# Samples' V and I from the raw weight blocks in column groups, squares added on VectorE, one load moved ahead, in a hybrid decoder layer

## The chip, the cores and the metric

The kernel is one launch on the 8 cores of one Trainium2 chip. There is no exchange between cores: core c takes positions 128 c to 128 c + 127 of the prompt as its own, reads the whole prompt for keys, values and the recurrence, and takes sample c with its paged cache. The metric is the time in microseconds (us) of the slowest core.

## What is computed

One layer of a hybrid decoder. An adaLN modulation of a pre-RMSNorm feeds one input projection, whose columns go to two groups of heads: an HGRN2 gated recurrence (group A, 4 heads of 128) and a differential attention (group B, 4 heads of 2 x 64, values of 128). Both outputs go through one output projection, a gate and the residual.

```python
mod = silu(c) @ w_ada + b_ada                     # shift, scale, gate
h = rms_norm(x, norm_w) * (1.0 + scale) + shift   # prompt: 1024 tokens, sample: 8 tokens a core
qa, fa, ia, ga, za, qb, kb, vb, zb = split(h @ w_in)       # nine sections of 512 columns
# group A: log forget gate from fa, scan over time, values ia, sigmoid(ga), RMSNorm, silu(za)
# group B: keys and values = 4096 paged tokens + own (samples), causal (prompt), values vb
out = concat([y_a, y_b]) @ w_out
x_new = x + gate * out
```

## The kernel before

**Tokens.** A core holds its tokens as 1032 columns: 896 of other cores (`PRE`, the "pre" tokens, seven tiles of 128, tile numbers 0 to 6), its own 128 (tile `NT` = 7), and its sample's 8 (tile `NT + 1`). The pre tokens arrive in two parts: the first 512 (`xA`, `x_first`) and the other 384 (`xB`, `x_second`).

**Units.** The work of TensorE (PE) is a hand-made list, `UNITS`, each with one of three `proj` banks of PSUM, and `steps` hung behind units by `schedule()`: `put(u, ...)` places a step behind unit u on every engine that has a part in it. Each engine runs its parts in this one order, and semaphores join them. The kinds of unit are:
- "own": a section's block of 128 columns for own and sample tokens, float32, 8 matmuls on the raw weight block (16 instructions, 136 columns each);
- "tok": two blocks (256 columns) of V or I for one tile of tokens, with tokens on the output's partitions. Weights and activations are split in a high and a low part (`Wh`, `Wl`, `hT`), so it takes 3 matmuls per 128 rows, 24 in all. Tile `NT + 1` is such a unit with 8 output partitions: four of them, two of V (section VB) and two of I (section IA);
- "pre": a block of K for 512 or 384 pre tokens; "all": a block of the forget gate F for 344 tokens; "early" and "late": the output projection.

**Step names used below.** `xa_sq`: ScalarE (ACT) squares the first tokens, and PE sums each of the 8 squares over channels with a matmul on ones (L1370), in the stage that loads `w_ada` and multiplies it (L1358). The sums' rsqrt is `rsx_ok`, which VectorE (DVE) needs to scale xA (L1019), after which it copies the modulation out of PSUM (L1022). `h_val`, `h_hi`, `h_lo`: the modulated tokens and their two parts, in 24 pieces. `split` r: ACT copies block r of `HEAVY` to `Wh` (L787), DVE subtracts it to `Wl` (L1079). `HEAVY` is V's four blocks, K's four, F's four, I's four, and only four stand in `Wh` and `Wl` at a time, so split 4 (K block 0) follows the last unit that uses V block 0. `score` c: 128 columns of the sample's scores against the cache (L1496); `turn_keys` (L1151) turns the next keys on DVE, `add_bias` (L1138) takes the scores out; `s_max` ends with two exponentials on ACT (L861). `s_turn` (L1512) and `s_value` (L1530): turned probabilities times cached values, four pairs of pages a step. GpSimd (POOL) issues the gathers of cached keys (L632) and values (L647); a value slot comes free when PE has used it, and between two value gathers POOL adds the causal mask to the bias (L660). `f_scan`, `f_turn`: the recurrence's running sums. `b_sum`, `b_out`: group B's norm. `o`, `o_sum`, `y`: group A's output for two heads at a time, with ACT's rsqrt at L724 and L725 and DVE's products at L1330 and L1331, behind which `ya_ok` lets the early units start.

**Loads.** SP issues weight blocks into four `raw` slots in the order of use (`LOADS`); a slot's next load waits for its last reader. V's blocks 0 to 2 have places of their own (`direct`). `x_second` is issued behind the load of own unit 3 (Q's last block).

Of the kernel before, what the change touches and what calls it, by code (L numbers as in the profile page):

```python
# [77 lines left out]
SMALL = 842  # L78
# [47 lines left out]
TOK_TILES = [NT + 1, NT] + list(range(NT))  # L126
# [7 lines left out]
def plan():  # L134
# [6 lines left out]
    units += [("tok", VB, 0, t) for t in (NT, NT + 1, 4, 5, 6)]  # L141
    units += [("tok", VB, 1, NT + 1), ("pre", KB, 0, 0), ("tok", VB, 1, NT), ("pre", KB, 0, 1), ("pre", KB, 1, 0)]
# [30 lines left out]
def schedule():  # L173
# [75 lines left out]
    put(f0 + 2, ("b_sum", 0))  # L249
# [3 lines left out]
    put(f0 + 5, ("b_out", 0))  # L253
# [4 lines left out]
    put(i0 + 2, ("ends", 0))  # L258
    put(i0 + 4, ("ends_turn", 0))
    for n in range(len(LEVELS)):  # L260
        put(i0 + 3 + n, ("lev_d", n))
        put(i0 + 4 + n, ("lev_m", n))
        put(i0 + 5 + n, ("lev_p", n))
    n = i0 + 5 + len(LEVELS)
    put(n, ("diag", 0))
    put(n + 1, ("window", 0))
    put(i0 + NT + 2, ("s_start", 0))
# [3 lines left out]
    e0 = i0 + 2 * (NT + 2)  # L271
# [46 lines left out]
def program(nc, stack, a, outs):  # L318
# [5 lines left out]
    def sem(name):  # L324
# [30 lines left out]
    silu_c, lo_t = take(KT_N, 32), take(2, OS)  # L355
    shf, amp, gate, badd = take(KT_N, 2), take(KT_N, 2), take(KT_N, 2), take(4)
# [93 lines left out]
             "tab_t tab_ok wa_used ada_t mod_ok modT_t lamd_ok lame_ok lbe_ok lbm_ok amp_ok idx_ok ho_dve ho_act "  # L450
# [40 lines left out]

    def half(g):
# [36 lines left out]
    def _(sp):  # L529
# [39 lines left out]
        for l in range(N_ADA, N_LOADS):  # L569
# [3 lines left out]
            if l == load_of("unit", 1):  # L573
                sp.wait_ge(s["sq_used"], KT_N)
                weights(direct[1], *HEAVY[1], direct_in[1])
            if l == load_of("unit", 3):
# [38 lines left out]
    def _(pool):  # L615
# [4 lines left out]
        def keys(n):  # L620
# [3 lines left out]
            elif n < KVR:  # L624
                pool.wait_ge(s["split_ok"], n + 1)
            elif n == KVR:

                pool.wait_ge(s["sq_used"], KT_N + 1)
# [1182 lines left out]
```

## Time and profile before

| | us |
|---|---|
| median of the runs | 433.23 (429.66 to 433.9, 3 runs) |
| the profiled execution | 435.02 |
| its span on the slowest core (core 3) | 433.2 |
| spans of the 8 cores | 422.9 to 433.2 |
| PE busy | 390.7 (90%) |
| weight loads of PE | 331.1 (76%) |
| DVE busy | 165.1 (38%) |
| ACT busy | 143.2 (33%) |
| POOL busy | 53.9 (12%) |
| data moved | 66.58 MB, mean 154 GB/s |

Time in the table's rows counts from the first instruction of the core. A row of the timeline gives start, length, engine, line, operation, output and input, count, and in brackets the idle time before it with what ended it. A float32 matmul is two instructions in the trace. PEclk is the granted clock of TensorE as a share of 2.4 GHz.

### The profile page before, as it was taken

To read this page: it belongs to the slowest core of one execution; us is meant where nothing else is said; L and a number is where in the kernel's file an instruction comes from. 1 tells how busy PE (TensorE), PEld (TensorE's weight loads), DVE (VectorE), ACT (ScalarE), POOL (GpSimd) and SP (SyncE) were. 2 spreads that over 40 slices of the span, in tenths; PEclk is the share of its full clock that TensorE was granted. 3 is DMA by queue.
4 is the path that set the end of the run, shared out by engine and by line. 5 is a ranking of instruction groups with operands and counts; after the bars stand their busy time and mean duration, and the time that the engine had idled before them with its cause. 6 is when DMAs were issued, how large, how long until landed. Compare 5 with 4: busy or idle time off the path is not lost.

```text
span 433.2 us, 7523 instructions; the slowest of 8 cores (422.9 to 433.2 us)
## 1 busy us (share of the span) xinstructions
PE 390.7 (90%) x3174; PEld 331.1 (76%) x3174; DVE 165.1 (38%) x403; ACT 143.2 (33%) x272; POOL 53.9 (12%) x67
## 2 busy tenths in 40 slices
PE   2569587898998899999999899999999899999996
PEld 0112187798887688897778789998889799899985
DVE  0110576796664401116434450025355636221014
ACT  2222244844100402122454442144676533211110
POOL 0000006232322136320202000000000000000001
PEclk9989967888888778888889999999999899999999
DMA  7997899986372528553322366741523000120162
GB/s 201 264 326 239 235 294 320 260 250 247 104 238 74 184 93 303 178 172 120 124 48 78 128 198 190 218 143 50 195 61 134 0 2 2 47 82 2 45 196 103
DMA packets 21754, 66.58 MB, mean 154 GB/s; under 512 B 4554, under 2 KB 5739, under 8 KB 21687
## 3 DMA queue, kind: packets, MB, share of 16 engines
q1 hardware_dynamic: 15256, 44.91, 33.4%
q0 software_dynamic: 5824, 21.04, 15.2%
q10 hardware_dynamic: 640, 0.15, 0.6%
q8 instruction: 25, 0.41, 0.4%
q14 instruction: 9, 0.07, 0.1%
HBM read 63.36 MB, written 2.72 MB: 153 GB/s over the span
## 4 chain that ended last, share of the span: by engine, by line
PE 58%; DVE 3%; ACT 3%; DMA 1%; issue 1%; DVEq 0%; ACTq 0%
PE proj L1455 8%; PE proj L1456 7%; PE proj L1457 7%; PE proj L1428 5%; PE proj L1447 5%; PE proj L1448 5%; PE proj L1449 5%; PE work L1530 2%; PE work L1573 2%; PE work L1594 2%; PE proj L1398 2%; PE work L1561 1%; PE work L1671 1%; DMA raw<-w_out 1%; PE work L1544 1%; PE work L1612 1%
## 5 line engine op out<-in xcount | busy, mean ns | idle before, releaser
L1447 PE MATMUL proj<-Wh,hT 128*128 128x256 f32 (+1 forms) x288 | 89.0, 309 | 0.0
L1448 PE MATMUL proj<-Wl,hT 128*128 128x256 f32 (+1 forms) x288 | 85.0, 295 | 0.0
L1449 PE MATMUL proj<-Wh,hT 128*128 128x256 f32 (+1 forms) x288 | 85.0, 295 | 0.0
L1455 PE MATMUL proj<-hT,Wh 128*128 128x344 f32 (+2 forms) x160 | 58.9, 368 | 1.3 <-DVE Wl L1079 1.3
L1447 PEld LDWEIGHTS proj<-Wh,hT 128*128 128x128 f32 (+1 forms) x288 | 56.3, 196 | 3.8 <-issue 2.4
L1448 PEld LDWEIGHTS proj<-Wl,hT 128*128 128x128 f32 (+1 forms) x288 | 56.4, 196 | 1.5 <-issue 0.5
L1449 PEld LDWEIGHTS proj<-Wh,hT 128*128 128x128 f32 (+1 forms) x288 | 56.1, 195 | 1.0
L1456 PE MATMUL proj<-hT,Wh 128*128 128x344 f32 (+2 forms) x160 | 56.4, 353 | 0.0
L1457 PE MATMUL proj<-hT,Wl 128*128 128x344 f32 (+2 forms) x160 | 56.2, 352 | 0.0
L1428 PE MATMUL proj<-hO,raw 128*128 128x136 f32 x384 | 51.9, 297 | 4.4 <-DMA raw<-w_in 3.0
L1428 PEld LDWEIGHTS proj<-hO,raw 128*128 128x128 f32 x384 | 50.0, 206 | 6.3 <-issue 6.1
L1455 PEld LDWEIGHTS proj<-hT,Wh 128*128 128x128 f32 x160 | 31.9, 200 | 9.6 <-issue 6.5
L833 ACT ACTIVATE region<-proj 128x256 f32<-128x256 f32 x32 | 12.2, 383 | 72.9 <-PE proj L1449 72.8
L1456 PEld LDWEIGHTS proj<-hT,Wh 128*128 128x128 f32 x160 | 32.0, 200 | 1.6 <-issue 0.3
L1457 PEld LDWEIGHTS proj<-hT,Wl 128*128 128x128 f32 x160 | 31.9, 200 | 1.6
L1358 PE MATMUL work<-raw,small 128*32 128x512 f32 x64 | 18.2, 771 | 16.4 <-DMA raw<-w_ada 8.8
L704 POOL DMA_DIRECT2D sp<-region x1 | 0.6, 574 | 195.5 <-DVE region L1337 195.5
L1358 PEld LDWEIGHTS work<-raw,small 128*32 128x32 f32 x64 | 2.5, 119 | 27.5 <-DMA raw<-w_ada 16.0
L1151 DVE STREAM_TRANSPOSE region<-region 128x1024 uint32<-128x1024 uint32 x16 | 19.0, 1224 | 9.7 <-PE work L1496 9.6
L1079 DVE TENSOR_TENSOR Wl<-raw,Wh 128x1024 fp32r<-128x1024 f32 x13 | 15.6, 1220 | 14.0 <-ACT Wh L787 14.0
L632 POOL DMA_INDIRECT region<-cache_k,idx x16 | 16.0, 998 | 34.0 <-DVE region L1151 23.5
L647 POOL DMA_INDIRECT region<-cache_v,idx x16 | 15.1, 944 | 38.5 <-PE work L1530 24.6
(234 smaller groups left out, 524.9 us busy)
## 6 DMA issues: line engine op xcount, KB each, us to landing
raw<-w_in SPq DMA_DIRECT2D x37, 512.0 KB, 5.0
raw<-w_ada SPq DMA_DIRECT2D x24, 512.0 KB, 5.1
raw<-w_out SPq DMA_DIRECT2D x8, 384.0 KB, 5.2
region<-x_first SPq DMA_DIRECT2D x4, 512.0 KB, 11.8
region<-up_scratch POOLq DMA_DIRECT2D x4, 448.0 KB
region<-w_in SPq DMA_DIRECT2D x3, 512.0 KB, 7.2
region<-x_second SPq DMA_DIRECT2D x4, 384.0 KB, 14.2
raw<-w_out SPq DMA_DIRECT2D x2, 512.0 KB, 4.8
```

Source lines behind the costliest of these rows:

```text
L632: pool.indirect_dma_start(out=key_slot(n), out_offset=None, in_=cache_k, in_offset=bass.IndirectOffsetOnAxis(ap=idx_k[:, n:n + 1], axis=0) ...
L647: pool.indirect_dma_start(out=flat(value_slot(n)), out_offset=None, in_=cache_v, in_offset=bass.IndirectOffsetOnAxis(ap=idx_v[:, n:n + 1], ...
L1079: tt(Wl[:, r % WS, :], weights_in(r)[0], Wh[:, r % WS, :].bitcast(F32), ALU.subtract).then_inc(s["split_ok"], 1)
L1151: nc.vector.transpose(KTs[:, (n % 2) * 2 * SEC:(n % 2 + 1) * 2 * SEC].bitcast(U32), key_slot(n).bitcast(U32)).then_inc(s["transposed"], 1)
L1358: ins = mm(W[32 * c:32 * c + 32, 2, :], silu_c[:, k, :], raw[:, l % RAW, (c % 2) * SEC:(c % 2 + 1) * SEC], start=(k == 0), stop=(k == KT_N ...
L1428: ins = mm(bank[:, 0:OS], w[:, k * P:(k + 1) * P], hO[:, k, :], start=(k == 0), stop=(k == KT_N - 1))
L1447: mm(out, hT[:, k, 0, tok], wh, start=(k == 0), stop=False)
L1448: mm(out, hT[:, k, 0, tok], wl, start=False, stop=False)
L1449: ins = mm(out, hT[:, k, 1, tok], wh, start=False, stop=(k == KT_N - 1))
L1455: mm(bank[:, 0:c1 - c0], wh, hT[:, k, 0, c0:c1], start=(k == 0), stop=False)
L1456: mm(bank[:, 0:c1 - c0], wh, hT[:, k, 1, c0:c1], start=False, stop=False)
L1457: ins = mm(bank[:, 0:c1 - c0], wl, hT[:, k, 0, c0:c1], start=False, stop=(k == KT_N - 1))
```

## The change

1. The four units of tile `NT + 1` are gone. In their place a step `vx_mm` r follows for each of the eight V and I blocks: 8 float32 matmuls of the 8 sample tokens (`hs`, a packed copy that ACT makes in `h_own`) on the raw weight block, 128 columns each, row block k into column group k % 4, so that four partial sums stand on partitions 0, 32, 64 and 96 of a bank. `vx_sum` adds them: one copy on ACT, three additions on DVE, all 8 x 512.
2. PE's sums of the first tokens' squares: DVE adds the eight squares as they come (`added`, 7 additions of 128 x 512), and PE does one matmul behind load 12. The bucket table's five matmuls come one load earlier.
3. Own K block 0 is loaded ahead of `x_second`: SP issues the second part's constants, direct block 2 and `x_second` only behind the load of unit 4.
4. With two units less, steps move: the score steps now stand behind tiles 7, 4, 5 and 6 of V, so `s_max` is followed at once by K block 0's first unit; the first turned probabilities stand behind that unit, `s_value` 0 one unit and `s_value` 1 one unit later than before (behind k0 + 1 and k0 + 3), `s_value` 2 and 3 where they were; `b_out` stands with `b_sum` behind F's third unit; the recurrence's tail stands one unit earlier against the first I unit, and the output projection two.
5. A raw slot of a V or I block comes free only when `vx_mm` has read it too.

```diff
-TOK_TILES = [NT + 1, NT] + list(range(NT))
+TOK_TILES = [NT] + list(range(NT))
...
-    units += [("tok", VB, 0, t) for t in (NT, NT + 1, 4, 5, 6)]
-    units += [("tok", VB, 1, NT + 1), ("pre", KB, 0, 0), ("tok", VB, 1, NT), ("pre", KB, 0, 1), ("pre", KB, 1, 0)]
+    units += [("tok", VB, 0, t) for t in (NT, 4, 5, 6)]
+    units += [("pre", KB, 0, 0), ("tok", VB, 1, NT), ("pre", KB, 0, 1), ("pre", KB, 1, 0)]
...
-    put(q0 + 2, ("split", 0))
-    put(q0 + 3, ("split", 1))
+    put(q0 + 2, ("split", 0), ("vx_mm", 0))
+    put(q0 + 3, ("split", 1), ("vx_mm", 1))
...
-    put(kb + 1, ("split", 2), ("qk_sq", 0))
+    put(kb + 1, ("split", 2), ("vx_mm", 2), ("qk_sq", 0))
...
+    put(kb + 3, ("vx_mm", 3))
+    put(va + 2, ("vx_sum", 0))
...
-    for u, (turned, at) in enumerate(((vr + 5, k0), (k0 + 1, k0 + 2), (k0 + 3, k0 + 4), (k0 + 5, k0 + 6))):
+    for u, (turned, at) in enumerate(((k0, k0 + 1), (k0 + 2, k0 + 3), (k0 + 3, k0 + 4), (k0 + 5, k0 + 6))):
...
-    put(f0 + 2, ("b_sum", 0))
+    put(f0 + 2, ("b_sum", 0), ("b_out", 0))
...
+    put(i0, ("vx_sum", 1))
+    put(i0 + 1, ("ends", 0))
...
+            if HEAVY[split][0] == IA:
+                put(i, ("vx_mm", split))
...
-            if l == load_of("unit", 3):
+            if l == load_of("unit", KB0):
...
+        for k in range(1, KT_N):
+            added(sqa, k, 0)
...
-            if l in (6, 8, 10, 12):
-                for k in (l - 6, l - 5):
-                    pe.wait_ge(s["sq_ok"], k + 1)
-                    mm(W[:, 1, :], ones, sqa[k % SQA], start=(k == 0), stop=(k == KT_N - 1)).then_inc(s["sq_used"], 1)
-            c = l - 8
+            if l == 12:
+                pe.wait_ge(s["sq_added"], KT_N - 1)
+                mm(W[:, 1, :], ones, sqa[0], start=True, stop=True).then_inc(s["sq_used"], 1)
+            c = l - 7
...
+        def vx_mm(r):
+
+            n, b = VX.index(r) // 4, HEAVY[r][1]
+            pe.wait_ge(*weights_in(r)[1:])
...
+            for k in range(KT_N):
+                g = 32 * (k % 4)
+                ins = mm(vx_bank(n)[g:g + QS, b * P:(b + 1) * P], hs[:, k, :], weights_in(r)[0][:, k * P:(k + 1) * P],
+                         start=(k < 4), stop=(k >= 4), skip_group_check=True)
+            ins.then_inc(s["vx_used"], 1)
```

Three places where the order on an engine changes. The first is ACT at the end of the scores. `Wh` is the high part of K's blocks 0 and 1 (splits 4 and 5), 128x1056 the exponentials of `s_max`, 128x256 and 8x256 copies of V's units. Before:

```order
L833 ACTIVATE region<-proj 128x256 x2
L861 ACTIVATE region,small<-region,small 128x1056 x2
L833 ACTIVATE region<-proj 128x256
L787 ACTIVATE Wh<-raw 128x1024 x2
L835 ACTIVATE region<-proj 8x256
L879 ACTIVATE region<-proj 128x512
```

And of the change:

```order
L847 ACTIVATE region<-proj 128x256 x5
L880 ACTIVATE region,small<-region,small 128x1056 x2
L802 ACTIVATE Wh<-raw 128x1024 x2
L898 ACTIVATE region<-proj 128x512
```

Before, PE had the unit of the 128x256 copy and that of the 8x256 copy between the scores and K's first unit (the 128x512 row); now it has none.

The second is DVE behind the third V tile of the second half, where it takes the scores out (ISA 128x2x64), splits the own tokens (`hT<-hO,hT`) and turns the next keys. Before:

```order
L1151 STREAM_TRANSPOSE region<-region 128x1024 x2
L1138 ISA region,small<-work,region 128x2x64
L1138 ISA small 128x1
L1138 ISA region,small<-work,region 128x2x64
L1138 ISA small 128x1
L1040 TENSOR_TENSOR hT<-hO,hT 128x8x136
L1151 STREAM_TRANSPOSE region<-region 128x1024 x2
```

And of the change:

```order
L1184 STREAM_TRANSPOSE region<-region 128x1024 x2
L1171 ISA region,small<-work,region 128x2x64
L1171 ISA small 128x1
L1171 ISA region,small<-work,region 128x2x64
L1171 ISA small 128x1
L1109 TENSOR_TENSOR region<-work,region 8x512 x3
L1067 TENSOR_TENSOR hT<-hO,hT 128x8x136
L1184 STREAM_TRANSPOSE region<-region 128x1024 x2
```

The three additions of `vx_sum` 0 stand ahead of the split and of the keys.

The third is ACT at the end of I's units: 128x256 copies of I's units, the rsqrt of `y` 0 (two rows of 128x272), and the copy of the state (`region<-work 128x256`) of the step behind the first early unit. Before:

```order
L957 ACTIVATE region<-region 128x272
L833 ACTIVATE region<-proj 128x256 x2
L724 ACTIVATE region<-work,small 128x272
L725 ACTIVATE region<-region 128x272
L833 ACTIVATE region<-proj 128x256
L952 ACTIVATE region<-work 128x256
```

And of the change:

```order
L976 ACTIVATE region<-region 128x272
L847 ACTIVATE region<-proj 128x256 x2
L739 ACTIVATE region<-work,small 128x272
L740 ACTIVATE region<-region 128x272
L971 ACTIVATE region<-work 128x256
```

The rsqrt of `y` 0 now follows the last I unit, where one more unit stood behind it before.

## Rows read from the trace of the kernel before

**Rows 1.** Cores: span and mean granted clock of the slowest.
```profile
core 3: 433.2 us, clock 0.910
```
**Rows 2.** Waits of PE on core 3: total us, times, longest.
```profile
PE work L1382 <- DVE region L1022: 4.6, 1, 4.6
PE proj L1428 <- DMA raw<-w_in: 3.0, 1, 3.0
...
PE work L1612 <- DVE region L1264: 2.2, 1, 2.2
PE work L1468 <- DVE region L1075: 2.1, 1, 2.1
```
**Rows 3.** Stretches: us, busy (count) of PE, PEld, DVE, ACT, POOL, clock, DMA, GB/s.
```profile
28.00:32.00 4.00, 4.00 (x10) 1.18 (x8) 0.00 (x0) 1.12 (x2) 0.00 (x0) 0.72 1.00 344
40.00:44.00 4.00, 4.00 (x11) 0.92 (x9) 0.00 (x0) 0.00 (x0) 0.00 (x0) 1.00 0.49 149
113.70:116.90 3.20, 3.20 (x24) 3.12 (x24) 3.02 (x3) 0.15 (x1) 0.30 (x1) 0.81 0.58 213
344.90:348.00 3.10, 3.10 (x18) 3.10 (x17) 1.47 (x4) 0.52 (x1) 0.00 (x0) 0.55 0.00 0
369.54:372.39 2.85, 2.85 (x33) 2.02 (x24) 1.64 (x6) 0.77 (x3) 0.00 (x0) 1.00 0.03 6
```
**Rows 4.** Granted clock in tenths over 40 equal slices of core 3's span.
```profile
PEclk9989967888888778888889999999999899999999
```
**Rows 5.** Timeline of PE, core 3, the last two sums of squares.
```profile
45.05 1.98 PE L1370 MATMUL work<-region,cst 128*128 128x512 f32 x4
```
**Rows 6.** Timeline of ACT, core 3, copy of own unit 4.
```profile
72.84 0.28 ACT L817 ACTIVATE region<-proj 128x136 f32<-128x136 f32 x1 [2.46 <-PE proj L1428]
```
**Rows 7.** Timeline of PE, core 3: an own unit, a score, a value step.
```profile
91.88 2.41 PE L1428 MATMUL proj<-hO,raw 128*128 128x136 f32 x16
...
107.74 1.26 PE L1496 MATMUL work<-region 128*32 128x128 f32 x32
...
157.68 2.29 PE L1530 MATMUL work<-region 128*16 128x128 f32 x64
```
**Rows 8.** Timeline of DVE, core 3: split of own tokens, keys; an 8 x 512 copy.
```profile
113.88 1.29 DVE L1040 TENSOR_TENSOR hT<-hO,hT 128x1088 fp32r<-128x1088 f32 x1 [1.97 <-ACT hT L808]
115.09 2.36 DVE L1151 STREAM_TRANSPOSE region<-region 128x1024 uint32<-128x1024 uint32 x2
355.93 0.68 DVE L1281 COPY region<-work 8x512 f32<-8x512 f32 x1 [2.68 <-PE work L1623]
```
**Rows 9.** Timeline of PE, core 3: score 3 after a wait.
```profile
118.00 1.26 PE L1496 MATMUL work<-region 128*32 128x128 f32 x32 [0.97 <-DVE small L1138]
```
**Rows 10.** Timeline of core 5, all engines, end of scores to K's first unit.
```profile
133.69 0.18 DVE L1138 CUSTOM_DVE_ANT_0 region<-work,region 128x32 f32<-128x32 f32 x1
...
135.17 1.18 ACT L861 ACTIVATE region<-region,small 128x1056 f32<-128x1056 f32 x1 [2.90 <-DVE small L1161]
...
138.84 2.36 DVE L1079 TENSOR_TENSOR Wl<-raw,Wh 128x1024 fp32r<-128x1024 f32 x2 [3.52 <-ACT Wh L787]
...
140.64 0.53 PE L1455 MATMUL proj<-hT,Wh 128*128 128x512 f32 x1
```
**Rows 11.** Timeline of POOL, core 3: value gathers 9 and 11, the mask.
```profile
170.66 0.95 POOL L647 DMA_INDIRECT region<-cache_v,idx  x1 [1.83 <-PE work L1530]
...
172.82 2.11 POOL L660 TENSOR_TENSOR region<-region,negm 128x896 f32<-128x896 f32 x1
175.09 0.95 POOL L647 DMA_INDIRECT region<-cache_v,idx  x1 [0.16 <-issue]
```
**Rows 12.** Value gathers of L647: us from issue to landing, core 3.
```profile
DMA to landing us min/median/max: 4.9/6.0/6.0
```
**Rows 13.** Timeline of core 3, ACT and DVE: `y` 0.
```profile
401.62 0.48 ACT L724 ACTIVATE region<-work,small 128x272 f32<-128x272 f32 x1
...
403.09 0.44 DVE L1331 TENSOR_TENSOR hO<-region 128x272 f32<-128x272 f32 x1
```

More of the change, by code:

```diff
@@ L77 @@
 R_N = 60
-SMALL = 842
+SMALL = 906
 RAW = 4
@@ L257, in schedule @@
     put(f0 + KT_N + 3, ("gate_turn", 0))
-    put(i0 + 2, ("ends", 0))
-    put(i0 + 4, ("ends_turn", 0))
+    put(i0, ("vx_sum", 1))
+    put(i0 + 1, ("ends", 0))
+    put(i0 + 3, ("ends_turn", 0))
     for n in range(len(LEVELS)):
[L261 to L264, printed above, removed]
+        put(i0 + 2 + n, ("lev_d", n))
+        put(i0 + 3 + n, ("lev_m", n))
+        put(i0 + 4 + n, ("lev_p", n))
+    n = i0 + 4 + len(LEVELS)
     put(n, ("diag", 0))
     put(n + 1, ("window", 0))
-    put(i0 + NT + 2, ("s_start", 0))
+    put(i0 + NT + 1, ("s_start", 0))
     put(n + 2, ("o", 0))
@@ L355, in program @@
     silu_c, lo_t = take(KT_N, 32), take(2, OS)
+    hs = take(KT_N, QS)
     shf, amp, gate, badd = take(KT_N, 2), take(KT_N, 2), take(KT_N, 2), take(4)
@@ L498, in sq_at @@
         return 0 if k == 0 else 1 + (k - 1) % (n - 1)
+    VX = [r for r in range(len(HEAVY)) if HEAVY[r][0] in (VB, IA)]
     def key_slot(n):
@@ L538, in load @@
                 was, n = LOADS[l - RAW]
+                if was == "split" and n in VX:
+                    sp.wait_ge(s["vx_used"], VX.index(n) + 1)
                 sp.wait_ge(*{"ada": (s["wa_used"], n + 1), "gate_mm": (s["gate_used"], n + 1), "split": (s["split_ok"], n + 1),
@@ L793, in h_own @@
                        scale=amp[:, k, 0:1]).then_inc(s["ho_act"], 1)
+            act.wait_ge(s["ho_dve"], 1)
+            act_fn(hs, hO[:, :, OWN:OS], ACT.Copy).then_inc(s["ho_act"], 1)
         def h_hi(n):
@@ L819, in unit @@
                 cols = slice(b * 256, b * 256 + 256)
-                if sec == VB and part == NT + 1:
-                    act.wait_ge(s["pads_zero"], 3)
-                if sec == IA and part == NT + 1:
+                if sec == IA and part == NT:
                     act.wait_ge(s["av_done"], H)
@@ L961, in y @@
             rsqrt(flat(rs[:, half(g)]), W[:, g, 0:2 * OS], P, s["ors_ok"])
-        part = {f.__name__: f for f in (xb_sq, xb_rs, split, h_own, h_hi, h_split, unit, qk_sq, qk_norm, s_max, z_gates, key_sq, key_sum, a_score,
+        part = {f.__name__: f for f in (xb_sq, xb_rs, vx_sum, split, h_own, h_hi, h_split, unit, qk_sq, qk_norm, s_max, z_gates, key_sq, key_sum, a_score,
                                         a_turn, b_sq, b_out, f_scan, f_turn, ends, ends_turn, lev_d, window, s_start,
@@ L1079, in split, with vx_sum @@
             tt(Wl[:, r % WS, :], weights_in(r)[0], Wh[:, r % WS, :].bitcast(F32), ALU.subtract).then_inc(s["split_ok"], 1)
+        def vx_sum(n):
+            dve.wait_ge(s["vx_ok"], 2 * n + 1)
+            for c in range(1, 4):
+                ins = tt(vx[0:QS, :], vx_bank(n)[32 * c:32 * c + QS, :], vx[0:QS, :], ALU.add)
+                if c < 3:
+                    own.done(dve, ins)
+            ins.then_inc(s["vx_ok"], 1)
         def unit(i):
@@ L1339, in state @@
                 stt(S0[:, h, :], S0[:, h, :], ebs[:, h:h + 1], W[:, 1, h * P:(h + 1) * P], ALU.mult, ALU.add).then_inc(s["ss_ok"], 1)
-        part = {f.__name__: f for f in (xb_sum, h_own, h_val, h_lo, h_split, split, turn_keys, add_bias, state, unit, qk_norm, s_max, s_turn, s_out, s_sel, gate_mod,
+        part = {f.__name__: f for f in (xb_sum, vx_sum, h_own, h_val, h_lo, h_split, split, turn_keys, add_bias, state, unit, qk_norm, s_max, s_turn, s_out, s_sel, gate_mod,
                                         gate_turn, z_gates, key_sum, a_score, a_soft, b_sq, b_out, f_scan, f_turn,
@@ L1434, in unit @@
             if kind == "tok":
-                if part < NT:
-                    if part >= XA // P:
-                        pe.wait_ge(s["h_lo"], 3 * KT_N)
-                else:
+                if XA // P <= part < NT:
+                    pe.wait_ge(s["h_lo"], 3 * KT_N)
+                if part == NT:
                     pe.wait_ge(s["hown_ok"], 1)
-                tok = slice(part * P, part * P + P) if part <= NT else slice(PRE + OWN, NPOS)
-                out = bank[0:tok.stop - tok.start, 0:2 * P]
+                tok = slice(part * P, part * P + P)
+                out = bank[:, 0:2 * P]
                 for k in range(KT_N):
@@ L1698, in state @@
             ins.then_inc(s["ds_done"], 1)
-        part = {f.__name__: f for f in (unit, xb_sum, qk_sum, score, s_turn, s_value, s_sel, gate_mm, gate_turn, key_sum,
+        part = {f.__name__: f for f in (unit, xb_sum, vx_mm, qk_sum, score, s_turn, s_value, s_sel, gate_mm, gate_turn, key_sum,
                                         a_score, a_turn, a_value, b_sum, f_turn, ends_turn, lev_p, diag, s_start, o,
```

73 lines of the change are left out of this document (43 added, 30 removed).

## The prediction

> **What bounds the kernel now.** I read the cores first: core 3 ends last, at 433.2 us [rows 1]. The page gives PE 90% of that span and every other engine under 40%, so PE work that goes is worth its time wherever nothing takes its place; the question at each place is which wait ends last there. The list of PE's waits comes next: 4.6 us for the copy of the modulation, 3.0 for own K block 0's weights, 2.2 for the last scan, 2.1 for the second part's sum of squares [rows 2]. Then stretches of the timeline, since the granted clock is not one number: V's third tile runs at 0.81 and its 24 matmuls take 3.20 us, while the unit of tile NT + 1 from 369.54 runs at 1.00 and takes 2.85 us [rows 3]. So an 8-token unit costs as much as a 128-token one. Behind the 2.2 us wait the stretch from 344.9 shows 0.55, near the lower level of 1.2 GHz, and holds 18 matmuls in 3.1 us where 2.1 would do (18 x 2.85 / 24): such a wait costs about 1.0 us more behind it [rows 3]. The slices of the page show where the clock is high: 0.7 to 0.8 from slice 7 to 22, about 65 to 240 us, and mostly 0.9 or more outside [rows 4].
>
> **Sums of squares.** Eight matmuls of 512 columns go and one stays. A pair took 1.98 us, 1.9 to the next work [rows 5], so 7 x 0.96 = 6.7 us leave PE between 28 and 47 us. DVE's seven additions are hidden: it was idle there, 0.00 busy in both stretches of [rows 3]. Is all of it gained? The stretch from 28 moved 344 GB/s at a DMA share of 1.00, that from 40 only 149 at 0.49 [rows 3]: transfers had run ahead into the four slots and then waited for PE. Eight transfers of 0.52 MB stand between 26.8 us and load 12's landing (six weight blocks, two parts of x); at 344 GB/s they take 12.2, so load 12 lands at about 39. With its product and four slots' latency I put its end at 41.4 and the one remaining sum's at 42.4, where the last one ended at 47.0. Rsqrt, DVE's scaling and the copy follow as before, so the first own unit moves as much. **-4.6** (bounds -3.6, if loads come 1 us later, and -6.7, if PE alone sets it).
>
> **K block 0 ahead of x_second.** PE's 3.0 us go, but ACT and DVE work behind own unit 4 in order. ACT was idle 2.46 us before it could copy that unit [rows 6], and its queue then carries the pieces, splits and squares that end in the 2.1 us wait of [rows 2]. So 2.5 is what this path gives, less `vx_mm` 0 on it, 0.5: **-2.0** (bounds -1.0 and -3.0). `vx_mm` 2 and 3 hide in the 2.1 us.
>
> **vx_mm.** No row shows 8 columns. The nearest are a score, 32 instructions of 128 columns in four column groups in 1.26 us with 32 columns, and a value step, 64 in 2.29 with 16 [rows 7]; 16 instructions make 0.6 us, 0.5 at full clock. The other bound is an own unit, 16 instructions of 136 columns without groups, 2.1 to 2.4 us [rows 7]. I take 0.6, since the shape is nearest to the value step's. The Trainium skill ("TensorE: Matmul & The Clock Gate", Part 3) says the same of outputs on different 32-partition strips, that they run concurrently; by its factor of 2.38 for three groups the eight steps would come to about 7 us, an estimate, in place of 4.4.
>
> **V's tail.** Two units of 3.2 us go: **-6.4** [rows 3]. What takes their place:
> - DVE, ahead of the next keys at the third tile: three additions of 8 x 512, by the 0.68 of such a copy 2.05 us. DVE had 1.97 us idle there, but ACT's copy of about 0.6 comes first, behind V's own, and only 0.5 of the additions fits in; keys and `add_bias` end 1.5 us later, and score 3 had already waited 0.97 for them [rows 8, 9]. The wait becomes 2.5: **+1.5**, and **+1.0** for the clock (bound 0, if this wait leaves it alone).
> - K's first unit needs split 4, which ACT does behind the two exponentials. On core 5 the last scores were taken out from 133.69, the exponentials began at 135.17, `Wl` of the first block stood at about 140.0 (half of the 2.36 behind 138.84), and PE began at 140.64 [rows 10]. Two V units and the turns (0.9) had covered that. Without them PE waits some 6.4 us from the end of the scores at about 133.3 to 139.7, and the turns come after. The two units bring nothing here, +6.4, and the lower clock costs 1.0 on top. Core 3 lost 2 to 3 us more than core 5 around the last scores; I can't say whether that stays, and take 0.5 off: **+6.9** (bounds +4.3 and +7.8).
> - `s_value` 2. Gather 9 goes out at 170.66, when `s_value` 1 has used its second pair of pages, and gather 11 at 175.09, behind the mask of 2.11 [rows 11]; it lands 4.9 to 6.0 us later [rows 12], so 9.3 to 10.4 behind gather 9's issue. `s_value` 1 ends 1.3 behind that issue. Then come turns and a key sum, 1.0, and one V unit, 3.2; `s_value` 2 begins at 5.5 and its last quarter at 7.2 to 7.5 (a quarter is 0.57, [rows 7]). PE waits 1.8 to 3.1: **+2.6.** There were two long units between before.
>
> V together: -6.4 + 1.5 + 1.0 + 6.9 + 2.6 = **+5.6**.
>
> **F and I.** Four `vx_mm` at full clock, +2.0. `b_out` now precedes the first scan on ACT and DVE; its rsqrt and products are of 544 columns, twice [rows 13], some 3 us, of which two units of cover leave little at the first turn, +0.4 (bounds 0 and 3). **+2.4.** Two units of I go, **-5.7** [rows 3]; the last `vx_mm` hides in the 2.2 us wait, **-0.5**. But `y` 0 now follows the last I unit, and the first early unit needs it. ACT's rsqrt began at 401.62, about 0.5 behind its unit's end, and DVE's last product ended at 403.53 [rows 13]: 2.4 us that one I unit covered. **+2.4**, and **+1.0** for the clock.
>
> **Sum.** -4.6 - 2.0 + 5.6 + 2.4 - 5.7 - 0.5 + 3.4 = -1.4 us: a span of 431.8, an execution of 433.6 beside its 435.02. The median before is 1.8 us under the profiled execution, so I forecast **431.8 us**: the same within 1%.
>
> **The rivals.**
> - The new waits don't show: gathers land in time, and short waits leave the clock alone. For it: value gathers before landed long ahead. Against: POOL's order, which puts the mask between 10 and 11, is as before. It takes 2.6 + 1.0 + 1.0 off: 427.2 us. Chance 0.22.
> - The clock comes back. From about 65 to 240 us it is 0.7 to 0.8 [rows 4], and a wait of over 6 us on every core at the same place might end that. V's unit would take 2.85 for 3.20 [rows 3]; over the 65 us from K's first unit to 225 that is 7 us: 424.8 us. For it: before the dense units, from 40 us, it was 1.00. Against: no row shows that a wait lifts it. Chance 0.10. The Trainium skill (same page, Part 1) calls 13/16 a peak-current limit on a die whose cores run dense matmuls, held while the load lasts; by that rule the gap may lift it.
> - Slower: column groups of 8 columns do not overlap. Then a `vx_mm` takes 2.1 us, 1.5 more, 12.0 for eight, of which 3 hide in the two waits of [rows 2]: 440.8 us. It decides from about 1.3 us a step on. For it: no row has 8 columns. Against: 16 and 32 overlap [rows 7]. Chance 0.05.
> - Also slower: x_second. It was issued at 52 us; it now waits for the first own unit's end, about 56, and must be there for the squares at about 72. It has 2.9 MB to share the queue with, 9 to 11 us at the rates of [rows 3], so it lands near 68. From 72 on each us costs one, for squares, table writes and key gathers alike; slower than before if it lands behind 74. Chance 0.08, at about 436.
>
> **How the numbers follow.** The forecast keeps 0.55. A measurement of this kernel can tell about 1%, 4.3 us, from no change: under 428.9 is faster, over 437.6 slower. Faster is the first two rivals and 0.02 of the forecast; slower the third, half of the fourth and 0.04 of the forecast with several bounds at once: 0.34, 0.53, 0.13. The range runs from 425.5, between the first rivals' times, to 437.0, where V's waits, b_out and the loads stand at their upper ends (0.9 + 0.5 + 2.6 + 1.0 over the forecast); it leaves out about 2 in 10. The forecast's own range is 428 to 435.
>
> **What would show it.** The first own unit starts near 52 us instead of 56.6, with no wait for w_in before unit 4; PE waits about 2.5 us before score 3, 6 before K's first unit, put down to `Wl`, 2 to 3 in the third value step, put down to cache_v, and 2.4 before the first early unit; a `vx_mm` takes 0.5 to 0.6. It is wrong if the first own unit starts above 54 or below 50, if the wait for K is under 4 us, or if the clock leaves 0.81 before 200 us.

## The result and the profile after

| | before | after |
|---|---|---|
| median of the runs, us | 433.56 (429.66 to 434.9, 4 runs) | 438.81 (438.01 to 439.54, 4 runs) |
| the profiled execution, us | 435.02 | 438.01 |
| spans of the 8 cores, us | 422.9 to 433.2 | 421.6 to 436.2 |
| PE busy, slowest core | 390.7 (90%) | 377.8 (87%) |
| DVE busy | 165.1 (38%) | 174.5 (40%) |

The changed kernel takes 1.0115 times as long, 95% interval 1.0066 to 1.0163: 5 us slower, where 431.8 was forecast, outside the range of 425.5 to 437.0. PE is busy 13 us less and idle 16 us more on the slowest core; the 13 us are not the removed work alone, since the granted clock differs between the two executions. In some executions a part of the chip runs at a lower granted clock and takes some per cent longer; the ratios and intervals leave such executions out.

The cores first, as in [rows 1]: core 3 again ends last, but core 0 stands 15 us ahead of it.

```profile
core 0: 421.6 us, clock 0.957
core 3: 436.2 us, clock 0.926
core 5: 434.3 us, clock 0.937
```

Then the granted clock over 40 slices, the line that answers to [rows 4]:

```profile
PEclk9975568889989869989999999999999999999899
```

Two things differ. Slices 4 to 6, 33 to 65 us, now stand at 0.5, 0.5 and 0.6, where they were 0.9, 0.9 and 0.6. And the stretch of 0.7 to 0.8 from slice 7 to 22 is gone: it is 0.8 to 0.9 mostly from slice 7 on. Core 3's PE in the load stage shows the first of them (start, length, line, count; the w_ada matmuls are L1391, the bucket table L1409, the one sum of squares L1402, own units L1460, `vx_mm` L1502):

```profile
30.79 1.92 PE L1391 MATMUL work<-raw,small 128*32 128x512 f32 x4 [0.63 <-DMA raw<-w_ada]
32.63 2.07 PE L1409 MATMUL proj<-region 33*128 33x512 f32 x2
34.64 1.92 PE L1391 MATMUL work<-raw,small 128*32 128x512 f32 x4
...
49.12 1.92 PE L1391 MATMUL work<-raw,small 128*32 128x512 f32 x4
50.97 2.08 PE L1402 MATMUL work<-region,cst 128*128 128x512 f32 x2
52.98 2.82 PE L1391 MATMUL work<-raw,small 128*32 128x512 f32 x12
60.02 1.11 PE L1414 MATMUL work<-cst,region 128*128 128x128 f32 x4 [4.23 <-DVE region L1049]
62.56 8.70 PE L1460 MATMUL proj<-hO,raw 128*128 128x136 f32 x48 [1.43 <-DVE hO L1063]
71.19 0.62 PE L1502 MATMUL work<-region,small 128*8 128x128 f32 x16
```

PE is not idle once from 30.8 to 55.8 us, but each group takes twice its time: 1.92 for w_ada, which took 1.05 with the clock at 1.00, 2.07 for a table. The first own unit starts at 62.56, 6.0 us later than before. The clock came back at 54.8 us on this core, behind the one sum of squares (51.0 to 53.0), and on the six others that had fallen at 50.7 to 52.8, on each within 2.2 us of the end of that sum. In the kernel before, with its eight sums, the clock was down between 25 and 45 us on cores 3 and 7 alone, and back before 35 us. The stretch of core 3 from 40 us, to set beside that of [rows 3] (clock 1.00, DMA share 0.49), says the same (columns as there): DMA has little to do, PE is the bound.

```profile
40.00:45.00 5.00, 5.00 (x9) 1.19 (x8) 0.00 (x0) 0.00 (x0) 0.00 (x0) 0.50 0.35 105
```

Core 0 shows the other case. Its waits for w_ada came differently, and it kept 1.00 until 44.4 us:

```profile
29.55 1.05 PE L1391 MATMUL work<-raw,small 128*32 128x512 f32 x4 [1.59 <-DMA raw<-w_ada]
30.54 1.12 PE L1409 MATMUL proj<-region 33*128 33x512 f32 x2
...
40.24 1.12 PE L1402 MATMUL work<-region,cst 128*128 128x512 f32 x2
...
50.89 7.62 PE L1460 MATMUL proj<-hO,raw 128*128 128x136 f32 x48 [1.43 <-DVE hO L1063]
```

Its sum ended at 41.3 and its first own unit started at 50.9: the prediction's 42.4 and 52. One core of eight did what was forecast for all, and it is the one that ends at 421.6.

PE's waits on core 3, as in [rows 2], without those inside the w_ada stage:

```profile
PE proj L1486 <- DVE Wl L1103: 8.5, 1, 8.5
...
PE work L1414 <- DVE region L1049: 4.2, 1, 4.2
PE work L1542 <- DVE small L1171: 3.1, 2, 2.5
PE work L1576 <- DMA region<-cache_v,idx: 2.6, 1, 2.6
PE proj L1430 <- issue: 2.3, 1, 2.3
PE work L1508 <- issue: 2.2, 1, 2.2
PE proj L1460 <- DMA raw<-w_in: 2.1, 1, 2.1
```

From the top: K's first unit for `Wl`, the modulation's turn, the scores, the third value step for cache_v, the first early unit for `y` 0, the second sum over q and k (`qk_sum` 1, L1508), and a w_in block. The two shown with "issue" have no releaser in the profile; theirs is put down by the order of the steps. The waits for `Wl`, the scores, cache_v and `y` 0 were forecast and the modulation's was there before; the w_in block was not forecast, and L1508 is new in this size.

### The profile page after: what moved, and what is told of

Read it like the earlier page. It is cut to its first block, busy times and chain, and to the rows that moved or that the text cites. A ratio compares the mean times of both kernels' runs of the same rounds, so it can differ in the third digit from the quotient of the medians.

```text
span 436.2 us, 7583 instructions; the slowest of 8 cores (421.6 to 436.2 us)
## 1 busy us (share of the span) xinstructions
PE 377.8 (87%) x3192; PEld 313.8 (72%) x3192; DVE 174.5 (40%) x416; ACT 142.0 (33%) x271; POOL 54.0 (12%) x67
## 4 chain that ended last, share of the span: by engine, by line
PE 51%; DVE 6%; ACT 4%; issue 2%; DMA 1%; POOL 1%; DVEq 0%; ACTq 0%
PE proj L1486 7%; PE proj L1487 6%; PE proj L1488 6%; PE proj L1460 5%; PE proj L1478 4%; PE proj L1479 3%; PE proj L1480 3%; PE proj L1430 3%; PE work L1640 2%; PE work L1619 2%; PE work L1717 2%; PE work L1607 1%; PE work L1576 1%; DMA region<-cache_v,idx 1%; DVE region L1294 1%
## 5 line engine op out<-in xcount | busy, mean ns | idle before, releaser
L1478 PE MATMUL proj<-Wh,hT 128*128 128x256 f32 x256 | 76.7, 300 | 0.0
L1479 PE MATMUL proj<-Wl,hT 128*128 128x256 f32 x256 | 72.5, 283 | 0.0
L1480 PE MATMUL proj<-Wh,hT 128*128 128x256 f32 x256 | 72.2, 282 | 0.0
L1486 PE MATMUL proj<-hT,Wh 128*128 128x344 f32 (+2 forms) x160 | 57.1, 357 | 8.5 <-DVE Wl L1103 8.5
L1460 PE MATMUL proj<-hO,raw 128*128 128x136 f32 x384 | 53.1, 300 | 3.6 <-DMA raw<-w_in 2.1
L1460 PEld LDWEIGHTS proj<-hO,raw 128*128 128x128 f32 x384 | 51.2, 209 | 6.2 <-issue 5.6
L1487 PE MATMUL proj<-hT,Wh 128*128 128x344 f32 (+2 forms) x160 | 54.9, 343 | 0.0
L1488 PE MATMUL proj<-hT,Wl 128*128 128x344 f32 (+2 forms) x160 | 54.8, 342 | 0.0
L1478 PEld LDWEIGHTS proj<-Wh,hT 128*128 128x128 f32 x256 | 48.9, 191 | 3.0 <-issue 2.5
L1479 PEld LDWEIGHTS proj<-Wl,hT 128*128 128x128 f32 x256 | 49.0, 191 | 0.7 <-issue 0.5
L1480 PEld LDWEIGHTS proj<-Wh,hT 128*128 128x128 f32 x256 | 48.8, 191 | 0.0
L1486 PEld LDWEIGHTS proj<-hT,Wh 128*128 128x128 f32 x160 | 30.6, 191 | 15.8 <-issue 14.2
L1391 PE MATMUL work<-raw,small 128*32 128x512 f32 x64 | 24.6, 1002 | 18.5 <-DMA raw<-w_ada 11.1
L1487 PEld LDWEIGHTS proj<-hT,Wh 128*128 128x128 f32 x160 | 30.5, 191 | 1.6 <-issue 0.2
L1488 PEld LDWEIGHTS proj<-hT,Wl 128*128 128x128 f32 x160 | 30.5, 191 | 1.5
L1391 PEld LDWEIGHTS work<-raw,small 128*32 128x32 f32 x64 | 3.0, 140 | 35.5 <-DMA raw<-w_ada 18.7
```

The source lines that it names most:

```text
L1391: ins = mm(W[32 * c:32 * c + 32, 2, :], silu_c[:, k, :], raw[:, l % RAW, (c % 2) * SEC:(c % 2 + 1) * SEC], start=(k == 0), stop=(k == KT_N ...
L1460: ins = mm(bank[:, 0:OS], w[:, k * P:(k + 1) * P], hO[:, k, :], start=(k == 0), stop=(k == KT_N - 1))
L1478: mm(out, hT[:, k, 0, tok], wh, start=(k == 0), stop=False)
L1479: mm(out, hT[:, k, 0, tok], wl, start=False, stop=False)
L1480: ins = mm(out, hT[:, k, 1, tok], wh, start=False, stop=(k == KT_N - 1))
L1486: mm(bank[:, 0:c1 - c0], wh, hT[:, k, 0, c0:c1], start=(k == 0), stop=False)
```

## The experiments

Ratios are to the kernel before, run beside each on the same chip; the chips differ from part to part, so kernels of different parts are compared by their ratios. "First own unit" and the stretches further down are medians over the eight cores of one profiled execution, read from each core's timeline.

### 1. Squares: what the sums on PE were for

`pe_sums` is the changed kernel with the sums back on PE, `dve_sums_alone` the kernel before with the change's sums, `filler` the changed kernel with three matmuls that nobody reads.

```diff
 # pe_sums, to the changed kernel (the semaphore counts that follow from it are left out)
-            if l == 12:
-                pe.wait_ge(s["sq_added"], KT_N - 1)
-                mm(W[:, 1, :], ones, sqa[0], start=True, stop=True).then_inc(s["sq_used"], 1)
+            if l in (6, 8, 10, 12):
+                for k in (l - 6, l - 5):
+                    pe.wait_ge(s["sq_ok"], k + 1)
+                    mm(W[:, 1, :], ones, sqa[k % SQA], start=(k == 0), stop=(k == KT_N - 1)).then_inc(s["sq_used"], 1)
 # filler, to the changed kernel, behind the wait for load l
+            if l in (7, 9, 11):
+                mm(W[:, 0, :], ones, raw[:, l % RAW, 0:SEC], start=True, stop=True)
```

> The changed kernel with the sums of the first tokens' squares back on PE (eight matmuls of 512 columns in pairs behind loads 6, 8, 10 and 12); all else as in the change. Theory A (clock): in the changed kernel PE is never idle between 30.8 and 55.8 us, but runs at a granted clock of 0.50 there, so four w_ada matmuls take 1.92 us for 1.05; the eight big matmuls had brought the clock up. With them back the w_ada groups take 1.05 us from about 35 us on, the first own unit starts at 56 to 57 us for 62.6, and the median is 438.8 - 6 = 433 us, or 6 us more if the granted clock of 0.81 comes back from 65 to 225 us. Theory B (loads): the changed kernel's w_ada came late (its waits for it are 11.1 us for 8.8) and the squares don't matter: first own unit at 62 or later, median 438 to 440.

Measured: first own unit 56.1 us with seven matmuls more on PE (61.0 without), median 435.2 us, the ratio 1.014 (1.000 to 1.027), beside the changed kernel's 1.035 of part 2. The clock was 1.00 from 30 to 45 us on seven cores and back by 35 us on the eighth.

> The kernel before with the squares' additions on DVE and one matmul on PE, nothing else changed. Theory A (clock): the w_ada matmuls stay at 0.50 (1.92 us for four) to about 50 us, the first own unit starts at 61 to 63 us for 56.6; 433.5 + 5.5 = 439 us if the granted clock of 0.81 between 65 and 225 us stays, 430 to 433 us if it goes as in the changed kernel. Theory B (loads, and the prediction's own step): the first own unit moves 4.6 us ahead, to 52, and the median is 429.

Measured: first own unit 59.8 us (55.7 before), ratio 1.0127 (1.0064 to 1.0191). The edit that was to bring 4.6 us costs 1.3% by itself. The granted clock was 0.50 to 0.54 on average from 30 to 50 us on seven cores.

> The changed kernel with three matmuls of 128x128 by 512 columns, float32, whose result nothing reads, ahead of w_ada's matmuls of loads 7, 9 and 11. Theory A (clock): they bring the clock up by about 33 us, the w_ada groups take 1.05 us, and although PE has 2.9 us more to do the first own unit starts at 51 to 53 us for 62.6; median 438.8 - 10 = 429 us. Theory B (PE's work itself or the loads bound the stage): the fillers cost 0 to 3 us, 439 to 442.

Measured: median 436.3 us, ratio 1.017 (1.003 to 1.030), and the cores fall into two kinds. Cores 0, 2 and 6 kept 1.00 and started the first own unit at 52.4, 55.4 and 54.8 us; cores 1 and 4 stood at 0.50 for over 20 us and started at 65.4 and 67.4. Core 1, whose clock fell behind waits of 1.96 and 1.98 us (L1391 is the filler here, L1393 w_ada):

```profile
27.29 1.05 PE L1393 MATMUL work<-raw,small 128*32 128x512 f32 x4 [1.96 <-DMA raw<-w_ada]
30.32 2.08 PE L1391 MATMUL work<-raw,cst 128*128 128x512 f32 x2 [1.98 <-DMA raw<-w_ada]
32.33 1.92 PE L1393 MATMUL work<-raw,small 128*32 128x512 f32 x4
...
40.04 2.07 PE L1391 MATMUL work<-raw,cst 128*128 128x512 f32 x2
```

So a filler behind the wait is too late for the fall, and fillers one at a time did not bring the clock back for 20 us on these two cores (on cores 3, 5 and 7 it came back soon behind 40 us). My own expectation (429) missed: three fillers cost their time and helped some cores only.

### 2. The same kernel on another chip

> The changed kernel itself, beside runs of the kernel before on the same chip. In the two profiled executions of the study's start the kernel before ran at a granted clock of 0.81 from 65 to 225 us and the changed one did not; in the runs of the kernel before beside the first four experiments the mean clock was 0.96 to 0.98 on most cores and the median 428 us. Theory A: the 0.81 belongs to the chip or the execution, not to the kernel; then the changed kernel still takes about 438 us, and beside a before of 426 to 428 the ratio is 1.02 to 1.03 instead of 1.0115. Theory B: it belongs to the kernel before; then the ratio stays near 1.01.

Measured: 442.1 us, ratio 1.0346 (1.0282 to 1.0410). The kernel before took 427.1 there. On all later chips it took 427 to 428, with mean clocks of 0.96 to 0.98 on most cores beside the 0.91 of [rows 1]. The stretch of 0.81 therefore goes with the execution, or with the chip of the first comparison, and not with the kernel before: it also stood on two cores of one execution of the changed kernel with fillers (`after_idle_fill`, core 2; us, busy of PE, PEld, DVE, ACT, POOL, clock, DMA, GB/s):

```profile
40.00:50.00 10.00, 9.10 (x30) 1.62 (x26) 1.92 (x4) 2.54 (x5) 0.00 (x0) 0.81 0.75 224
90.00:100.00 10.00, 6.84 (x51) 6.63 (x49) 6.99 (x11) 3.10 (x7) 1.98 (x2) 0.81 0.99 301
200.00:210.00 10.00, 9.48 (x114) 7.78 (x114) 5.92 (x12) 3.62 (x5) 0.00 (x0) 1.00 0.09 29
```

At equal clock the change costs about 3.5%, and the first comparison showed 1.15% because the kernel before ran its middle at 0.81 there, at least in its profiled execution.

### 3. The new waits one by one

`cover_k` puts two V units ahead of K's first unit, `vx_sum_later` moves the additions, `loads_back` moves the loads.

```diff
 # cover_k
-    units += [("pre", KB, 0, 0), ("tok", VB, 1, NT), ("pre", KB, 0, 1), ("pre", KB, 1, 0)]
-    units += [("tok", VB, 1, t) for t in (4, 5, 6)]
+    units += [("tok", VB, 1, NT), ("tok", VB, 1, 4), ("pre", KB, 0, 0), ("pre", KB, 0, 1), ("pre", KB, 1, 0)]
+    units += [("tok", VB, 1, t) for t in (5, 6)]
 # vx_sum_later
-    put(va + 2, ("vx_sum", 0))
+    put(vr + 1, ("vx_sum", 0))
 # loads_back
-            if l == load_of("unit", KB0):
+            if l == load_of("unit", 3):
```

> The changed kernel with two V units (tiles 7 and 4 of V's second half) ahead of K block 0's first unit instead of behind it; the steps stay behind the same unit numbers. Theory C (the wait for Wl of 8.5 us is a chain on ACT and DVE that starts with the last score, so work of PE ahead of it is free): the wait falls by two units of 2.85 us to about 2.8, median 438.8 - 5.7 = 433 us. Rival D (the stall only moves: split 5 or the value gathers, 2.6 us now, are late next): the wait falls, but waits behind K's first units and in the value steps grow by 3 to 5 us, median 437 to 439.

Measured: median 430.6 us, ratio 1.006 (1.000 to 1.012). The wait for `Wl` (7.8 us, mean of the cores) is gone entirely, with the wait for cache_v (2.4), since K's long units now lie between the value steps; the turned probabilities wait 2.0 for the exponentials instead. The stall did not move on: from the end of the scores to the end of the values it takes 45.1 us for 55.4, 10.3 less, where the two units alone are worth 5.7.

> The changed kernel with the copy and the three additions of the first vx_sum two V units later (behind tile 4 of the second half), where DVE is idle 2.4 us. Theory A: the 2.7 us wait before score 3 goes back to 1.0 or less and the half clock behind it (1.5 us over one score and one V unit) goes too: 2 to 3.5 us faster, median 435 to 437. Theory B (the additions are late for something else): the wait shows up two scores later, no change.

Measured: no change clear of noise, 440.3 beside 442.1 us, ratio 1.029 (1.022 to 1.036) beside 1.035 (1.028 to 1.041). The wait for the scores is 3.2 us a core as before, only later. DVE on core 5 shows why:

```profile
119.53 2.37 DVE L1184 STREAM_TRANSPOSE region<-region 128x1024 uint32<-128x1024 uint32 x2 [1.36 <-PE work L1542]
...
123.66 2.37 DVE L1184 STREAM_TRANSPOSE region<-region 128x1024 uint32<-128x1024 uint32 x2 [1.36 <-PE work L1542]
...
127.50 2.13 DVE L1109 TENSOR_TENSOR region<-work,region 8x512 f32<-8x512 f32 x3 [1.07 <-ACT region L863]
```

At a clock of 1.00 DVE stands idle 1.36 us between most of these scores; additions of 2.13 and 1.07 of waiting for the copy do not fit there as one piece.

> The changed kernel with x_second (and the constants and direct block 2 with it) issued behind the load of unit 3 again; all else as in the change. In the changed kernel x_second went out at 66 to 69 us on most cores (50 to 52 before), the first wait of PE for the second sum over q and k was 1.2 to 6.8 us (mean of the cores 3.7), and the wait for w_in before unit 4 or 5 was 2.2 for 2.8. Theory A (x_second late delays the key gathers, DVE stands at them and the own K block's copy behind it): back in its old place, the wait of the qk sum falls to 1 to 2 us and the w_in wait grows by 0.5 to 1: 1 to 3 us faster, median 436 to 438. Theory B (the load order is worth the 2.0 us of the prediction): 2 us slower, 440 to 441.

Measured: 435.4 us for 442.1, ratio 1.017 (1.009 to 1.024). The wait of `qk_sum` fell from 3.4 to 2.6 us, that for w_in from 2.1 to 1.3, both means of the cores. The cores' ends moved by 1.7 us only in the profiled executions, so how much of the 6.7 is the load order stays open (three runs, 431.7 to 437.9); that the new order gives no gain is shown, since the two intervals (1.009 to 1.024, 1.028 to 1.041) do not meet.

### 4. Together, and the clock by itself

`combined` has the sums on PE, the old load order, `cover_k` (the first turned probabilities behind the second V unit), `vx_sum_later`, and this in the early units:

```diff
...
+                if b == 0:
+                    part_of(i, range(2, KT_N - LATE), True)       # rows of group B
+                    part_of(i + 1, range(2, KT_N - LATE), False)
+                    pe.wait_ge(s["ya_ok"], 1)
+                ins = part_of(i, range(2) if b < 2 else range(KT_N - LATE), b > 0 and b % 3 == 0)
```

> The changed kernel with everything mended that the runs so far point to: the sums of squares on PE again, x_second issued behind the load of unit 3, two V units ahead of K's first unit with the first turned probabilities behind the second of them, vx_sum 0 two units later, and the first two early units doing group B's rows before they wait for group A's. The 8-token units stay replaced by vx_mm. From the changed kernel (cores' median end 427): first own unit -5, K's wait -7.8 and 1.0 of it back as a wait for the exponentials, value gathers' wait -2.4, score 3 -2.5, qk sum -2, early -2.3 and -1 of clock: about -20, so 418 to 421 us where the kernel before takes 426 to 428: ratio 0.98. Rival: the waits are chains that end at one place (the last scores, the gathers) and the gains don't add: 425 to 430, no better than before.

Measured: 420.6 us, ratio 0.982 (0.977 to 0.987). The gains add. With the early units reordered PE no longer waits 2.3 us for `y` 0.

> The combined kernel with the change's sums of squares again (seven additions on DVE, one matmul on PE behind load 12, bucket table one load earlier); all else as in the combined kernel, which took 420.6 us beside a before of 427.1. Theory A (clock): it spends 25 to 55 us at a granted clock of 0.50 on most cores, the first own unit starts at 59 to 62 us for 56.2, median 424 to 427. Theory B (loads): with x_second and the waits mended the additions on DVE bring their 4.6 us after all: first own unit at 52, median 416.

Measured: first own unit 61.2 us for 56.2. The median of the six runs is 425.9 us beside 427.5 (0.996, without an interval, since they scatter from 422.8 to 432.5). The start of the own units is therefore the firmer evidence.

> The kernel of combined_dve_sums with eight matmuls of 128x128 by 512 columns, float32, two each ahead of w_ada's matmuls of loads 7, 9, 11 and 13, whose result nothing reads: as much work on PE as the sums were, and none of their purpose. Theory A (the sums held the clock): as in the combined kernel: first own unit at 56 to 57 us where the clock holds, median 420 to 421. Rival (the sums on PE gave something else, such as the pacing of ACT's squares or of the loads): as combined_dve_sums, or worse by their own 7.7 us: 425 to 433.

Measured: 424.1 us, ratio 0.990 (0.985 to 0.994), first own unit 58.7: between the two theories. The clock was 0.67 to 1.00 from 30 to 40 us and 1.00 behind it, so the fillers brought it up; but they came one load later than the sums did, the first own unit started 2.5 us later than in `combined`, and the waits for w_in grew from 1.4 to 3.3 us. What makes the rest of the difference wasn't tried.

> The combined kernel with the three additions of vx_sum 0 each behind a V unit of its own (tiles 4, 5 and 6 of the second half; the copy on ACT one unit earlier). DVE has 1.36 us idle a score there; three additions at once took 2.1 and their wait for the copy 1.1, so PE waited 3.3 us for the scores wherever they stood. Theory A: one addition of 0.7 us fits into each idle stretch, the waits for add_bias fall from 3.3 to 1 us or less, 2.5 us faster with the clock that follows: median 418, ratio to the combined kernel 0.994. Rival: the own tokens' split on DVE (1.3 us) makes the wait as before: 1 us or nothing.

```diff
-    put(vr + 1, ("vx_sum", 0))
+    put(vr, ("vx_sum", 0))              # ACT's copy
+    for m in range(3):
+        put(vr + 1 + m, ("vx_add", m))  # one addition on DVE
```

Measured: 419.0 us, ratio 0.981 (0.976 to 0.987), beside 0.982 for the combined kernel: no gain clear of noise. The wait for the scores fell from 3.3 to 2.2 us, not to 1.

> As combined_2, but with the change's sums on DVE and twelve small matmuls (128x128 by 256 columns, float32, nothing reads them), three each ahead of the wait for w_ada's loads 5, 6, 7 and 8, where PE was idle about 2 us a load. Theory A (the clock falls in those waits and PE's light work behind them does not bring it back): it stays at 1.00 through the stage without the sums' work, first own unit at 51 to 53 us for 56.2, median 414 to 416. Rival: it falls nevertheless on some cores, as with the three fillers (52.5 to 55.4 us on the cores that kept it, 65 and 67 on two that did not), and since the slowest core counts the median is 420 to 428.

```diff
+            if l == 5:
+                pe.wait_ge(cst_in, 16)
+            if l in (5, 6, 7, 8):
+                for _ in range(3):
+                    mm(W[:, 0, 0:256], ones, cst[:, 0:256], start=True, stop=True)
             pe.wait_ge(*slot(l))
```

Measured: 418.3 us, ratio 0.976 (0.970 to 0.982), the lowest median of the study, though its interval overlaps that of `combined_2`, and short of the 414 to 416 expected. First own unit 52.7 us, and the clock was 1.00 on all eight cores from 25 to 45 us. Core 5 (fillers L1396): the waits for w_ada, 2 us before, are 0.2 to 1.2, and the groups take 1.05.

```profile
25.50 1.05 PE L1399 MATMUL work<-raw,small 128*32 128x512 f32 x4 [1.20 <-DMA raw<-w_ada]
26.48 1.56 PE L1396 MATMUL work<-cst 128*128 128x256 f32 x6
28.23 1.05 PE L1399 MATMUL work<-raw,small 128*32 128x512 f32 x4 [0.19 <-DMA raw<-w_ada]
29.21 1.56 PE L1396 MATMUL work<-cst 128*128 128x256 f32 x6
31.08 1.05 PE L1399 MATMUL work<-raw,small 128*32 128x512 f32 x4 [0.30 <-DMA raw<-w_ada]
32.06 1.12 PE L1417 MATMUL proj<-region 33*128 33x512 f32 x2
```

Last, the same twelve matmuls in the changed kernel, and in the kernel before with DVE's sums:

> The changed kernel, all of it as it stands, with the twelve small matmuls ahead of the waits for w_ada's loads 5 to 8. Nothing else differs, so the difference to the changed kernel (442.1 us beside a before of 427.1, ratio 1.035) is what the half clock of the load stage costs it. Theory A: the granted clock stays at 1.00 from 25 to 50 us, the first own unit starts at 52 to 53 us for 61.8, and the median falls by 8 to 9 us to 433 to 434, ratio 1.014 to 1.018; what is left over the kernel before is the new waits. Rival (the loads of w_in, moved as much earlier, come no earlier, and the 9 us are waited for at unit 4 and the second sums): first own unit at 52, but ratio 1.025 or more.

Measured: 431.9 us, ratio 1.012 (1.008 to 1.017) for 1.035. One edit that computes nothing gives the changed kernel 2.2%, 9 us. First own unit 53.8 us. The rest, 1.2% over the kernel before, is what the other steps cost.

> The kernel before with the squares' additions on DVE (as dve_sums_alone, which took 1.3% more than the kernel before) and the same twelve small matmuls. This is the prediction's first term by itself, with the clock held. Theory A: the first own unit starts at 52 to 53 us for about 56, and the kernel is 3 to 4.6 us faster than before: ratio 0.989 to 0.993. Rival (what follows is bound by the loads of w_in and x_second, which do not move): first own unit at 52, but the second sums at the same time as before, ratio 0.998 to 1.002.

Measured: 424.1 us, ratio 0.994 (0.990 to 0.998) for 1.013, first own unit 53.1 us. The waits for w_in grew to 3.9 us (2.8 before): part of the lead is waited for there.

## Why the prediction missed

Medians over the cores, in us; "scores" are those of 128 columns, "values" the four steps of `s_value` on cached values. Each row is a median by itself, so rows do not add up exactly. "Old order" is `dve_sums_alone`, which has the units of the kernel before and, like the changed kernel, no stretch of 0.81.

| stretch | before | old order | changed | `combined_idle_fill` |
|---|---|---|---|---|
| first own unit starts | 55.7 | 59.8 | 61.0 | 52.7 |
| first own unit to the first score | 42.9 | 41.1 | 43.7 | 44.0 |
| scores | 37.6 | 34.7 | 38.3 | 35.0 |
| their end to the end of the values | 54.8 | 50.5 | 55.4 | 45.5 |
| values' end to Z | 43.1 | 38.6 | 38.6 | 38.6 |
| the last three together, first score to Z | 135.4 | 123.7 | 131.5 | 119.2 |
| F | 54.9 | 54.9 | 57.4 | 57.4 |
| I to the first early unit | 68.1 | 67.4 | 64.6 | 62.1 |
| early unit to PE's last instruction | 24.7 | 24.3 | 26.0 | 25.3 |

One row of the timeline of PE, core 3, of the kernel before belongs to the first point, the first pair of its sums:

```profile
28.63 2.78 PE L1370 MATMUL work<-region,cst 128*128 128x512 f32 x4
```

- **Sums of squares, -4.6: the step that failed.** The working took for granted that the w_ada groups keep their 1.05 us when the sums go. It had the row against it in its own group: the stretch from 28 us stood at 0.72 in [rows 3], a clock on its way up, and what PE did while it rose was the first two sums in the row above: 2.78 us, where the later pairs took 1.98. Without them it stayed at 0.50 and the term became +6.0 on core 3: a miss of 10.6, more than the whole error. With the clock held by fillers, the first own unit of `dve_sums_idle_fill` starts at 53.1 us, 2.6 earlier than before and not 4.6 (the fillers are PE's own work in that stage), and the kernel is 2.6 us faster (0.6% of 427). Core 0 of the changed kernel, which kept its clock without fillers, started 4.1 earlier than core 0 before (50.9 for 55.0), so the working was near for a PE at full clock. None of the rivals named this: no stage was asked what keeps its clock up. The sign that the prediction gave for being wrong here, a first own unit above 54 us, came (62.6).
- **K block 0 ahead, -2.0: not there.** The wait for w_in went from unit 4 to the next own unit (2.15 us on core 3, at 82.3). From the first own unit to the first score it takes 2.6 us more than in the old order, and `loads_back` is no slower. x_second went out at 69.2 us on core 3, not about 56; 6 us of that are the first step's. The rival of x_second saw that it could be late and named the squares; what shows is `qk_sum`, which waits 3.6 us a core (0.8 before, 2.7 in the old order without the stretch of 0.81), with DVE standing 0.2 to 1.5 us for cached keys on six of the eight cores. That the second makes the first was not tried.
- **vx_mm, 0.5 to 0.6: right.** 0.62 us at 1.00 (L1502 above); column groups of 8 columns overlap, and that rival is out. The Trainium skill ("TensorE: Matmul & The Clock Gate", Part 3) says so of distinct column strips; the trace agrees, 16 instructions in 0.62 us. The eight steps come to about 5 us by that row, nearer to the 4.4 than to the 7 of the page's factor.
- **V, +5.6: mechanism right, sizes low.** Old order to changed, first score to Z, is 123.7 to 131.5: +7.8. The units were worth 5.7 at 1.00, not 6.4. The scores cost 3.6 for 2.5. K's wait was 6.8 on cores 4 to 7, where 6.4 was worked out from core 5, but 8.4 to 9.3 on cores 0 to 3, and K's first unit ran at half clock behind it (on core 0 its matmuls of 512 columns took 0.63 us, then 0.40). With cache_v it is 10.2 (means of the cores, 7.8 and 2.4) for 9.0 (6.4 and 2.6). Where 0.5 us was taken off for core 3, nearly 2 had to be added (8.5 beside core 5's 6.8).
- **F right, I near.** F +2.5 for +2.4. I to the early unit -2.8 from the old order, or -3.6 on core 3 from the kernel before, for -3.8 without the clock; the wait for `y` 0 is 2.31 for 2.4, and the end is 1.3 to 1.7 longer for 1.0.
- **The clock in the middle: a rival half right.** The 0.81 did not come back to 1.00 behind K's wait; it was never there (1.00 at 70 us on core 3). The chance of 0.10 asked for the wrong cause. The 0.81 hid some 12 us of the loss in the profiled execution (first score to Z: 135.4 before, 123.7 in the old order). The medians of the runs differ less: the kernel before took 433.6 us there and 427.1 beside `after_again`, the changed one 438.8 and 442.1, which is the 10 us between the two comparisons; why the changed kernel was 3 us faster on the first chip stays open.

At the clock of the later runs the misses are 9.9 us at the sums (+5.3 for -4.6), 4.6 between the first own unit and the first score, where the load order acts (+2.6 for -2.0), 2.2 in V, 0.1 in F, 1.0 in I and 0.7 behind it: -1.4 becomes +17, beside the 15 that `after_again` shows (0.0346 x 427.1). The first comparison showed 5 of it.

## What to carry to other kernels

Before taking work off PE in a stage that waits for loads, ask what the granted clock does there without it: here the big matmuls between light ones were what held it up, and at 0.50 the light ones became the bound. If the work is to go, fill the waits themselves (12 small matmuls ahead of four waits gave 2%), not the time behind them. And where units are removed, look for the chain that ran beside them, here exponentials, `Wh` and `Wl`, and put other independent units there: that was worth 10 us.

## What was not expected of the hardware

- PE busy without a gap for 25 us (core 3, 30.8 to 55.8 us), and at 0.50 until 54.8: being busy did not raise the clock, while PE did w_ada with 32 columns of weights and tables of 33 rows. The same work kept 1.00 where it had started at 1.00 (core 0). The Trainium skill ("TensorE: Matmul & The Clock Gate", Part 1, on oscillation) tells of short bursts between DMA waits that start at the low clock each time. Here too the clock fell behind waits for a DMA (1.96 and 1.98 us in `filler`), but it stayed low although the waits had ended.
- The level of 0.81 stood on cores 2 and 3 of a die while cores 0 and 1 ran at 1.00 for the most part (`after_idle_fill`, mean clocks 0.902 and 0.910 beside 0.949 and 0.958). The Trainium skill (same page, Part 1) calls 13/16 a limit on the whole die. The kernel before agrees, with all eight cores at 0.81 from about 65 to 225 us; the pair of cores does not, and there the measurement decides.
